# Loading eight experts' weights: each step's four transfers divided by halves of the partitions instead of by fours of experts

### Which function is being tuned?

```python
def moe_swiglu(x, w_router, w1, w3, w2):
    logits = jnp.einsum('nd,de->ne', xf, w_router).astype(jnp.float32)
    top_logits, top_idx = lax.top_k(logits, TOP_K)
    gates = jax.nn.softmax(top_logits, axis=-1)
    ...
    def expert_block(args):
        xb, e = args
        h = jax.nn.silu(xb @ w1[e]) * (xb @ w3[e])
        return h @ w2[e]

    y = lax.map(expert_block, (x_blocks, block_expert)).reshape(rows, D)
    y = y * gate_pad[:, None].astype(y.dtype)
    ...
```

### What was edited?

Before, a step's four transfers were two halves of the experts by two runs of columns (`h`), each over all 128 partitions: 128 partitions x 4 experts x 512 columns. Now they are two halves of the partitions by the same two runs, each over all eight experts: 64 partitions x 8 experts x 512 columns. The number of transfers, their bytes, their order against each other by `q` and `h`, the contiguous run of 512 columns, the buffers and the semaphores' counts stay.

```diff
                 to = mring[c % 2].rearrange("p (e h c) -> p e h c", e=NE, h=2)
                 for q in range(2):
-                    four = slice(NE // 2 * q, NE // 2 * (q + 1))
+                    rows = slice(P // 2 * q, P // 2 * (q + 1))
                     for h in range(2):
                         if i < PK:
-                            src = ws_up[up_index(ph), h, :, four, st * CK * P:(st + 1) * CK * P]
+                            src = ws_up[up_index(ph), h, rows, :, st * CK * P:(st + 1) * CK * P]
                         else:
                             t = (2 * (i - PK) + h) * KE + PK * part
-                            src = ws_dn[2 * KE * KD // SLOT + t // SLOT, :, four, t % SLOT * P:(t % SLOT + CK) * P]
-                        sp.dma_start(to[:, four, h], src).then_inc(sem(f"moe_w{c % 2}"), 16)
+                            src = ws_dn[2 * KE * KD // SLOT + t // SLOT, rows, :, t % SLOT * P:(t % SLOT + CK) * P]
+                        sp.dma_start(to[rows, :, h], src).then_inc(sem(f"moe_w{c % 2}"), 16)
```

### What did one profiled run look like?

One profiled execution on the slowest core, in us unless ns is written; L12 is line 12 of the kernel. 1 busy time (PEld: TensorE's weight loads), 2 busy tenths in 40 slices (PEclk: granted clock), 3 DMA queues, 4 the chain that ended last, 5 costly groups with the idle time before them and its releaser, 6 DMA issues.

```text
span 3034.5 us, 73620 instructions
## 1 busy us (share of the span) xinstructions
PE 2801.9 (92%) x28282; PEld 2025.1 (67%) x28282; DVE 1851.6 (61%) x5407; ACT 1210.6 (40%) x3309; POOL 0.2 (0%) x4
## 2 busy tenths in 40 slices
PE   9989999989999989888989889988999999899998
PEld 7858997857555555555555555444588888557887
DVE  5656756564567676767666674775577643554444
ACT  3132212222566666666666662254222311243211
POOL 0000000000000000000000000000000000000000
PEclk9999999999999999999999999999999999999999
DMA  5444434463799999999999991100122212202432
GB/s 216 176 173 171 171 128 165 139 251 132 232 333 346 345 339 343 344 330 345 347 336 351 332 324 68 57 29 15 69 84 84 97 51 117 81 31 71 152 138 84
DMA packets 208573, 576.42 MB, mean 190 GB/s; under 512 B 9184, under 2 KB 9312, under 8 KB 181728
## 3 DMA queue, kind: packets, MB, share of 16 engines
q1 hardware_dynamic: 208224, 571.73, 53.9%
HBM read 570.65 MB, written 1.05 MB: 188 GB/s over the span
## 4 chain that ended last, share of the span: by engine, by line
PE 58%; DMA 19%; DVE 10%; ACT 6%; issue 3%; SPq 2%; ACTq 1%; DVEq 0%
PE P L678 21%; PE P L570 20%; DMA ring<-ws_moe 12%; DMA arena<-ws_moe 6%; PE P L1127 6%; ACT arena L1656 3%; SPq L520 2%; ACT ring L1656 1%; PE P L778 1%; DVE arena L1862 1%; PE P L620 1%; PE P L788 1%; DVE small L1820 1%; PE P L858 1%; DVE arena L2263 1%
## 5 line engine op out<-in xcount | busy, mean ns | idle before, releaser
L1127 PE MATMUL P<-arena 128*32 128x256 f32 x6496 | 374.9, 381 | 17.4 <-DMA arena<-ws_moe 16.5
L1127 PEld LDWEIGHTS P<-arena 128*32 128x32 f32 x6496 | 211.9, 111 | 163.1 <-DMA arena<-ws_moe 24.4
L1127 PE MATMUL P<-ring,arena 128*32 128x256 f32 x4256 | 263.3, 395 | 48.9 <-DMA ring<-ws_moe 48.1
L570 PE MATMUL P<-arena,ring 128*128 128x256 f32 (+1 forms) x1024 | 286.3, 438 | 8.3 <-ACT arena L1447 7.9
L570 PEld LDWEIGHTS P<-arena,ring 128*128 128x128 f32 x1024 | 192.9, 190 | 93.6 <-issue 60.9
L2263 DVE COPY arena<-arena 128x256 f32 x1008 | 210.0, 284 | 70.6 <-DMA arena<-ws_moe 67.1
L1656 ACT ACTIVATE arena<-arena 128x256 f32 x672 | 213.8, 402 | 98.1 <-DMA arena<-ws_moe 93.8
L1656 ACT ACTIVATE arena<-ring 128x256 f32 x672 | 213.9, 402 | 75.5 <-DMA ring<-ws_moe 63.8
L1127 PEld LDWEIGHTS P<-ring,arena 128*32 128x32 f32 x4256 | 141.3, 114 | 153.7 <-DMA ring<-ws_moe 60.1
L2263 DVE COPY arena<-ring 128x256 f32 x1008 | 210.5, 285 | 38.3 <-DMA ring<-ws_moe 27.8
L1127 PE MATMUL P<-arena,MIX 128*32 128x256 f32 x3360 | 195.0, 384 | 15.7 <-DMA arena<-ws_moe 15.5
(11 more groups left out here) (432 smaller groups left out, 3894.4 us busy)
## 6 DMA issues: line engine op xcount, KB each, us to landing
ring<-ws_moe SPq DMA_DIRECT2D x168, 1024.0 KB, 11.4
arena<-ws_moe SPq DMA_DIRECT2D x168, 1024.0 KB, 11.7
ring<-ws_b SPq DMA_DIRECT2D x137, 1024.0 KB, 4.8
ring<-ws_a SPq DMA_DIRECT2D x67, 1024.0 KB, 4.9
cst_sb<-cst SPq DMA_DIRECT2D x1, 1664.0 KB, 9.9
X_sb<-xT SPq DMA_DIRECT2D x1, 1024.0 KB, 4.9
X_sb<-ctxT SPq DMA_DIRECT2D x1, 1024.0 KB, 4.9
out<-Y SPq DMA_DIRECT2D x2, 512.0 KB, 2.6
```

The costliest lines, as they stand in the source:

```text
L570: ins = nc.tensor.matmul(bank(i, n), blockap(s, b % SLOT), rhs(kk), start=kk == 0, stop=kk == k - 1)
L1127: ins = nc.tensor.matmul(acc(g // 2)[BR * j:BR * (j + 1), g % 2], x[:, b * BR:(b + 1) * BR], weights_of(b), start=k == 0, stop=last and kk ...
```

### How fast was the old version?

| | before |
|---|---|
| time, median of 3 runs | 3028.78 us (3020.52 to 3030.15) |
| profiled execution | 3036.44 us |
| its span | 3034.5 us, mean granted clock 0.978 |
| busy: TensorE matmul / weight load | 2801.9 us (92%) / 2025.1 us (67%) |
| busy: VectorE / ScalarE | 1851.6 us (61%) / 1210.6 us (40%) |
| DMA | 576.42 MB, mean 190 GB/s |
| first and last matmul that reads the first step buffer | 771.4 and 1819.9 us |

### What happened to the run time?

New time over old: 1.2119, so slower.

The kernel became slower: 3665.69 us (median of 4 runs, 3663.51 to 3673.71) against 3028.05 us (4 runs), a ratio of 1.2119 with a 95% interval of 1.2101 to 1.2137, or 638 us more. The profiled execution has a span of 3663.2 us and a mean granted clock of 0.903. The instructions of TensorE, VectorE and ScalarE are the same as before; only the shape of the 336 transfers differs.

What follows compares the result with a forecast made beforehand. The prediction took the DMA transfers of the experts' weights as the bound: 84 steps at 18.5 us in place of 12.2 add 84 x 6.3 = 529 us to 3029, giving 3558, stated as 3560 us, range 3300 to 3720 us.

Steps and rivals of the forecast that it cites:

- path: Experts' weight steps: all added transfer time reaches the kernel's time, as transfers leave only about 1 us a step over TensorE.
- a point between two bounds: Experts' weight step: 18.5 us, a little over the middle of 12.2 and 24.4 us, adding 84 x 6.3 = 529 us.
- The upper bound's reason: Experts' weight transfers: each partition can't take more than 2.7 GB/s, so a step costs 24.4 us, adding 1025 us.
- The estimate from the 218 GB/s: Experts' weight transfers: partitions 0 to 63 reach 8 of 16 ports, so a step takes 19.2 us, the kernel about 3617 us.
- The rival of no loss: Experts' weight transfers: engines run apart, both halves take bytes, 343 GB/s and 3029 us stay; chance of within 0.3%: 0.09.

### Why was the prediction right in direction and short in size?

The forecast was a slower kernel, 3560 us in a range of 3300 to 3720; it took 3665.69 us, 638 us more than before. Direction and path were right; the size came from a point between two bounds, one of which rested on a reason that the runs refute, so that it came within 3% is in part luck.

**The main cause.** Before, each transfer went to all 128 partitions, and the experts' weights came at 343 GB/s; after, each goes to the lower or the upper 64, and they come at 209 GB/s, with all DMA engines busy both times. A 2 KB packet took 84 ns at the median before and 166 ns after. That is a matter of the partitions written. Two kernels loaded each step in three groups, 64 partitions and then twice 32, and let every step land before the next was issued. With the 64 partitions 32 to 95 first, the rate reached 343 GB/s for 2 us of a step, and over 72 steps it was 288 to 327 GB/s from 4 to 8 us after the first issue, with a median packet of 84 ns. With 0 to 63 first it was 207 to 212 GB/s there, with 165 to 166 ns. The first kernel took 3716.8 us, the second 3908.0 (one run each), with the same sizes of transfers in the same order; which partitions come first, and so which rows of memory, is all that differs. Two other reasons fall. With all eight experts in one transfer over 128 partitions, two transfers a step, the kernel took 3051.5 us against 3036.9 for the kernel before beside it, 0.6% more. And without the wait for landing, with the rows of 0 to 63 read but partitions 32 to 95 written, the early rate was 255 GB/s, as with the middle rows read and written (253), and not 210 as with 0 to 63 read and written.

The Trainium skill, SBUF — State Buffer, section "Door 1: The DMA port swizzle", gives partitions 0 to 63 eight of the sixteen ports and at most about 218 GB/s, and by its table 32 to 63 and 64 to 95 lie on different eights. The traces agree in the rates: 209 GB/s for a half, 343 for a stretch with 32 to 95.

**What bounds the stretch.** The prediction had the transfers as the bound, with about 1 us of slack over TensorE a step. This held: a step took 20.1 us at 209 GB/s in place of 12.6 at the 332 GB/s of the whole stretch before, and all of the 7.5 us reached the time (84 x 7.5 = 630 of 638 us).

**The step that was mis-sized.** The prediction bounded a step by 12.2 us (full rate) and 24.4 us (no partition takes more than 2.7 GB/s) and took 18.5, a little over the middle. It measured 20.1 us at 209 GB/s; the missing 1.6 us a step are 134 us. The step before was mis-sized too, the other way: 12.6 us over the whole stretch and not the 12.2 of its best rate, which takes back 34 us. Together that is about 100 of the 106 us by which 3560 fell short. The upper bound's reason, a limit of each partition, is not what the runs show: partitions 32 to 95 took 343/64 = 5.4 GB/s each for a while, those of a half 209/64 = 3.3. And in the kernel with 0 to 63 first the upper half followed as two quarters of 32, one after the other, and still took 202 to 221 GB/s over 72 steps (12 to 20 us after the first issue), some 6.5 for each partition of a quarter. So in these runs the limit goes with the half in which the partitions lie, and not with their number. The estimate from the 218 GB/s of the Trainium skill's SBUF — State Buffer, section "Door 1: The DMA port swizzle", 19.2 us a step and 3617 us, lay nearer.

**The rival of no loss.** It was that engines run apart and use both halves at once. They do run apart: a step's semaphore gets 64 increments as its transfers land, and after the change the last came 31.6 us after the step's first issue on average, the last but one 28.2 us, the eighth from the end 24.3 us. But that is a few increments, not half of them, and it brought no gain in rate: averaged over 72 steps no microsecond of a step moved more than 225 GB/s, and the median packet took 166 ns.

**What stays open.** Why the last increments fall behind the others wasn't tried, nor a kernel in which all partitions are written at the full rate by transfers of 64. That each half has eight ports of its own is the account of the Trainium skill, SBUF — State Buffer, section "Door 1: The DMA port swizzle"; the runs show the rates and the places, not the ports.

### What carries over to other kernels?

When transfers bound a stretch, divide the load along the free dimension (experts, columns) and let each transfer write all 128 partitions: here the cut by partitions cost 21% with no byte added. Read the DMA share together with GB/s: a share of 1.05 at 209 GB/s in place of 1.02 at 343 says that each packet has become slower, so look at where it goes and not at the queue. A rate that is better for part of the engines or part of a step is worth only what the step's last landing gives.

### What did the runs show of the hardware that was not expected?

A gain in rate can be lost to the last few landings, here by their spacing those of one engine. With partitions 32 to 95 loaded first, and the outer quarters after them, steps took 17.2 us at first and 20 to 21 us later, when the last landings had fallen about 11 us behind the rest; the whole took 3672.8 us, no less than with halves, although 41% of the packets took under 100 ns (3% with halves). In the kernel before, the last increment of a step came at most 3.4 us after the eighth before it; with halves the distance grew too, to about 8 us, but there the DMA engines were busy all the time (share 1.05) and the rate didn't fall.

TensorE's granted clock fell with the waits, and it seems to have cost nothing here. In the experts' stretch it was 0.97 before and 0.82 after; the same 16,064 matmuls were busy for 950.7 us before (739.7 to 1800 us) and 1104.0 us after (736.6 to 2410 us). In stretches of 2 us, in the kernels that let a step land before the next is issued, the clock falls to 0.50, the level of 1.2 GHz, after TensorE has been idle, stays there into the next step's first matmuls, and is back at 1.00, 2.4 GHz, while they run. As the DMA engines were busy throughout (share 1.05) and TensorE waited for landings all the same, the 153 us should lie within the time in which the next weights were still on their way; no run held the clock up to show it.
